# A hybrid diffusion step on one core: opening by token tiles, later turns, another order of the output product

## The chip, the cores and the metric

The kernel runs on one core of a Trainium2 chip. Five engines run side by side and meet at semaphores: TensorE (PE, its weight loads PEld) multiplies, VectorE (DVE) and ScalarE (ACT) read its results from PSUM, GpSimd (POOL) does small vector work, and SyncE (SP) issues most transfers. The metric is the device time of the whole program in microseconds, lower is better: before, 1726.54 us as the median of 3 runs (1725.77 to 1729.07).

## The reference, cut to what matters

Two layers share one shape. 128 context tokens and 512 latent tokens, 640 columns in all, of width 1024:

```python
h = _rms_norm(x, norm1_w) * (1.0 + sc1) + sh1
proj = h @ w_in
q, k, v, rq, rk, rv, gf, gb, fx = jnp.split(proj, split_pts, axis=-1)
attn = _blocked_gqa(q, k_all, v_all)
ret = silu(gf) * _head_group_norm(o_f) + silu(gb) * _head_group_norm(o_b)
four = _fourier_mix(fx)
mixed = jnp.concatenate([attn, ret, four], axis=-1) @ w_out
x = x + g1 * mixed
h2 = _rms_norm(x, norm2_w) * (1.0 + sc2) + sh2
x = x + g2 * _conv_ffn(h2, w_up, conv_w, conv_b, w_down)
```

The six modulation vectors (shift, scale and gain, twice) are `silu(c) @ w_mod + b_mod`, one row for the context and one for the latent tokens. A final norm follows the second layer.

## The kernel before

The stream `x` lies transposed, as 8 tiles of 128 features x 640 tokens. Every large product is done in three passes, high times high, high times low and low times high, with each operand split in two: ScalarE writes the high part (`w_hi`, `act_hi`), VectorE subtracts for the low part (`w_lo`, `act_lo`). A layer's weights come in 48 units of 1 MB, in halves, each unit giving two jobs on TensorE (t = 0 and 1). PSUM is used as four pairs of banks: PA and PB take the jobs by turns, PC and PD the small products beside them. PC and PD are handed out in a fixed order, the lists `C_USE` and `D_USE`: a use waits until the one before it in the list has been read and released (`take`, `give`, `c_free`). Each engine's order is written out by hand; nothing is scheduled.

The opening (lines 638 to 655 on TensorE). All five tiles of token rows land first (`row_in`), then for each of the 8 feature blocks five transposes fill a pair, and VectorE or ScalarE copies it to `x` (`first_copy`). ScalarE squares the rows between its copies (`first_square`), VectorE and GpSimd make the reciprocal root, TensorE spreads it over the partitions (`first_bc`), and VectorE multiplies (`first_normed`). The first shift and scale come in four blocks b from `w_mod`, 2 MB each in `m_first`: `first_products(b)`, ScalarE's copy of the sums (`first_rows_out`), `first_turn(b)` on TensorE, VectorE's bias (`first_bias`). ScalarE then writes a feature tile with shift and scale and its high part (`first_lead`), VectorE the low part (`first_rest`), and the first unit consumes tile by tile (`first_unit`, `blocks_between`).

The projections. Units 0 to 9 are the queries (0, 1), keys and values (2), retention queries, keys and values (`U_RQ`, `U_RK`, `U_RV`), the Fourier columns (`U_FX`), the Fourier table (`U_DFT`) and two gates. j = 2u + t counts the jobs. Beside them the gain rows are accumulated in `mod_ps`, one round r of eight tiles after the other; ScalarE copies the sums (`mod_rows`), `mod_turned(L, r)` turns them into PC on TensorE, and `gains(r)` on VectorE adds the bias and releases PC. `keys_turned(i)` transposes the retention keys into PC, `at_product` makes the decay products that `masked` on VectorE multiplies with masks, and `dft_job(t)` is half of the Fourier transform over positions, whose mirrored part VectorE fills in.

The output product begins with unit 10 (`U_OUT`), one 128-row block k of the mixed features after the other: k = 0 to 3 attention, 4 and 5 retention, 6 and 7 Fourier, in the order of `order`. `mixed_in(k)` holds its waits: `ret_sum`, `four_lo` and `o_ok` tell that a low part is written. `totals(3)` makes the last softmax sums, from which VectorE gets the last attention block.

## Time and profile before

| | |
|---|---|
| median of 3 runs | 1726.54 us |
| the profiled execution's own time | 1725.72 us |
| its span | 1723.9 us |
| TensorE busy | 1665.4 us, 97% |
| VectorE busy | 966.8 us, 56% |
| ScalarE busy | 584.8 us, 34% |
| mean granted TensorE clock | 0.99 |

The span runs from the first to the last instruction of one execution; the own time of that execution is 1.8 us longer. A wait in brackets behind a row is the idle time of that engine before the row, with the instruction or queue that ended it ("DVEq" is the instruction queue of VectorE, a release by the engine's sequencer). A busy share is a mean over the stretch it is given for. The granted clock is 1.00 for 2.4 GHz and 0.50 for 1.2 GHz.

### The profile page before, as it was taken

Reading aid. Unit: us, or ns where it says so; the run is one execution under the profiler, and the core shown is the slowest. Engines: PE = TensorE matmul, PEld = TensorE weight load, DVE = VectorE, ACT = ScalarE, POOL = GpSimd, SP = SyncE. Lnnn points to the kernel's source line nnn. Section 1 sums busy time; section 2 is a strip of 40 time slices with the busy share of each in tenths; the row PEclk is TensorE's granted clock in tenths of the full one; section 3 lists DMA queues with packets and bytes.
Section 4 is the critical chain, followed back from the end, with each engine's and each line's share of the span. In section 5 each row is a group of like instructions: output and inputs, shape, how many; then the busy total and the mean of one; then the engine's idle time right before and its main releaser. Section 6 shows DMA issues by size and latency. Waiting matters only on the chain.

```text
span 1723.9 us, 30642 instructions
## 1 busy us (share of the span) xinstructions
PE 1665.4 (97%) x11869; PEld 1523.0 (88%) x11869; DVE 966.8 (56%) x1450; ACT 584.8 (34%) x1054; POOL 162.5 (9%) x140
## 2 busy tenths in 40 slices
PE   5999999999999999999999989999999999999997
PEld 4888785499999999999988878747999999999997
DVE  4335547857654663466563354686676466436654
ACT  5413235526322331233262312453543233213332
POOL 2010016600000000000001000362000000000000
PEclk9999999999999999999999999999999999999999
DMA  9554501033234223222224643102222322222222
GB/s 319 171 205 147 176 21 56 1 104 104 86 124 126 73 73 123 71 76 73 74 89 145 220 148 107 56 1 67 75 62 65 106 63 82 75 73 74 73 74 74
DMA packets 174340, 169.51 MB, mean 98 GB/s; under 512 B 10382, under 2 KB 160996, under 8 KB 173344
## 3 DMA queue, kind: packets, MB, share of 16 engines
q1 hardware_dynamic: 171456, 159.49, 29.3%
q0 software_dynamic: 2784, 8.65, 1.4%
q8 instruction: 68, 1.11, 0.3%
q14 instruction: 32, 0.26, 0.0%
HBM read 159.71 MB, written 8.39 MB: 98 GB/s over the span
## 4 chain that ended last, share of the span: by engine, by line
PE 83%; DVE 9%; ACT 4%; issue 2%; SPq 1%; DMA 1%; DVEq 0%; POOLq 0%; POOL 0%; ACTq 0%
PE psum L564 83%; DVE mx L2189 1%; ACT w_hi L1451 1%; DMA m_first<-in_w_mod_dram 1%; ACT hf L1750 1%; DVE r_bc L2206 1%; DVE w_lo L1878 0%; DVE nbx L2201 0%; SPq L458 0%; SPq L451 0%; ACT x L1553 0%; DVE act_lo L2175 0%; DVE o_raw L2213 0%; ACT qe L1548 0%; DVE act_lo L2219 0%
## 5 line engine op out<-in xcount | busy, mean ns | idle before, releaser
L564 PE MATMUL psum<-act_hi,w_hi 128*128 128x320 f32 x2048 | 499.1, 313 | 9.2 <-DVE act_lo L2224 4.2
L564 PE MATMUL psum<-act_hi,w_lo 128*128 128x320 f32 x2048 | 490.2, 309 | 0.0
L564 PE MATMUL psum<-act_lo,w_hi 128*128 128x320 f32 x2048 | 489.6, 309 | 0.0
L564 PEld LDWEIGHTS psum<-act_hi,w_hi 128*128 128x128 f32 x2048 | 347.0, 188 | 23.3 <-issue 15.8
L564 PEld LDWEIGHTS psum<-act_lo,w_hi 128*128 128x128 f32 x2048 | 348.4, 188 | 0.0
L564 PEld LDWEIGHTS psum<-act_hi,w_lo 128*128 128x128 f32 x2048 | 348.0, 188 | 0.0
L1878 DVE TENSOR_TENSOR w_lo<-w_stage,w_hi 128x1024 fp32r<-128x1024 f32 x192 | 227.4, 1222 | 36.2 <-ACT w_hi L1451 29.3
L1451 ACT ACTIVATE w_hi<-w_stage 128x1024 fp32r<-128x1024 f32 x186 | 187.1, 1048 | 156.3 <-PE psum L564 133.7
L564 PE MATMUL psum<-g_hi,w_hi 128*128 128x320 f32 x704 | 171.3, 310 | 0.0
L564 PE MATMUL psum<-g_lo,w_hi 128*128 128x320 f32 x704 | 170.6, 309 | 0.0
L564 PE MATMUL psum<-g_hi,w_lo 128*128 128x320 f32 x704 | 170.6, 309 | 0.0
L2512 DVE TENSOR_SCALAR cv<-u_sb,conv_l 128x641 f32<-128x641 f32 x88 | 54.0, 613 | 160.5 <-ACTq L1803 160.2
L2679 POOL TENSOR_TENSOR rstd<-vsum,half 128x10 f32<-128x10 f32 (+1 forms) x18 | 26.4, 1465 | 1143.8 <-DVEq L1872 1143.8
L564 PEld LDWEIGHTS psum<-g_hi,w_hi 128*128 128x128 f32 x704 | 120.1, 188 | 0.9 <-issue 0.8
L564 PEld LDWEIGHTS psum<-g_hi,w_lo 128*128 128x128 f32 x704 | 120.3, 188 | 0.0
L564 PEld LDWEIGHTS psum<-g_lo,w_hi 128*128 128x128 f32 x704 | 120.2, 188 | 0.0
L1799 ACT ACTIVATE u_sb<-psum 128x128 f32<-128x128 f32 x84 | 22.5, 268 | 248.6 <-PE psum L564 247.9
L2363 DVE SCALAR_TENSOR_TENSOR x<-psum,mod,x 128x128 f32 (+2 forms) x96 | 36.3, 433 | 100.7 <-PE psum L564 100.7
L2516 DVE SCALAR_TENSOR_TENSOR cv<-u_sb,conv_l,cv 128x641 f32<-128x641 f32 x88 | 78.1, 888 | 12.3 <-DVE cv L2514 8.3
L2514 DVE SCALAR_TENSOR_TENSOR cv<-u_sb,conv_l,cv 128x641 f32<-128x641 f32 x88 | 78.1, 887 | 12.1 <-DVE cv L2512 6.2
L2671 POOL TENSOR_TENSOR x<-x,pt 128x512 f32<-128x512 f32 x60 | 78.5, 1336 | 21.2 <-ACT pt L1655 21.2
L1809 ACT ACTIVATE g_hi<-gf 128x640 f32 (+1 forms) x44 | 32.5, 739 | 136.5 <-DVE gf L2520 136.5
(277 smaller groups left out, 1956.9 us busy)
## 6 DMA issues: line engine op xcount, KB each, us to landing
w_stage<-in_w_up_dram SPq DMA_DIRECT2D x176, 256.0 KB, 3.7
m_stage<-in_w_mod_dram SPq DMA_DIRECT2D x64, 512.0 KB, 4.5
w_stage<-in_w_down_dram SPq DMA_DIRECT2D x80, 256.0 KB, 3.3
w_stage<-in_w_in_dram SPq DMA_DIRECT2D x72, 256.0 KB, 5.5
m_first<-in_w_mod_dram SPq DMA_DIRECT2D x8, 1024.0 KB, 11.5
w_stage<-in_w_out_dram SPq DMA_DIRECT2D x32, 256.0 KB, 5.5
m_next<-in_w_mod_dram POOLq DMA_DIRECT2D x16, 512.0 KB, 5.2
x_keep<-x SPq DMA_DIRECT2D x2, 2560.0 KB, 11.8
```

Source lines behind the costliest of these rows:

```text
L564: return pe.matmul(out, lhs, rhs, start=start, stop=stop, skip_group_check=True)
L1451: act.activation(w_hi[:, u % 2, 1024 * h:1024 * h + 1024], w_stage[:, h, :], ACT.Copy).then_inc(w_hi_ok, 1)
L1750: ins = act.activation(hf[:, k % 3, lo:hi], tn[:, k % 3, lo:hi], ACT.Identity, bias=mod[:, shift + k, g:g + 1], scale=scale[:, k, g:g + 1])
L1799: act.activation(u_sb[:, t, 1:1 + CTX], psum[:, a, 0:CTX], ACT.Copy)
L1809: act.activation(g_hi[:, 2 * i + s, :], gf[:, :], ACT.Copy).then_inc(g_hi_ok, 1)
L1878: dve.tensor_tensor(w_lo[:, u % 2, cols], w_stage[:, h, :], w_hi[:, u % 2, cols].bitcast(F32), ALU.subtract).then_inc(w_split, 1)
L2363: ins = dve.scalar_tensor_tensor(x[:, m, lo:hi], src, mod[:, gains + m, g:g + 1], x[:, m, lo:hi], ALU.mult, ALU.add)
L2512: chain.link(dve.tensor_scalar(cv[:, t, c1], u_sb[:, t, c1], conv_l[:, 1, bass.ds(tile, 1)], conv_l[:, 3, bass.ds(tile, 1)], ALU.mult, ALU ...
L2514: chain.link(dve.scalar_tensor_tensor(cv[:, t, c1], u_sb[:, t, 0:1 + TOK], conv_l[:, 0, bass.ds(tile, 1)], cv[:, t, c1], ALU.mult, ALU.add))
L2516: tell(dve.scalar_tensor_tensor(cv[:, t, c1], u_sb[:, t, 2:3 + TOK], conv_l[:, 2, bass.ds(tile, 1)], cv[:, t, c1], ALU.mult, ALU.add), cv_ok)
L2671: pool.tensor_tensor(total, pt[:, e, 0, :] if t == 1 else total, pt[:, e, t % 3, :], ALU.add).then_inc(p_added, 1)
L2679: pool.tensor_tensor(dst, vsum[:, at % (2 * NT):at % (2 * NT) + w], half[:, 0:w], ALU.pow).then_inc(rs_ok, 1)
```

## The change

Five things are done. (1) The opening goes by token tiles: each of the five row tiles has its own transfer and semaphore, TensorE transposes one tile after the other (8 blocks each), and the squares follow the landings. Twenty transposes of the identity into PC, which nobody reads, stand behind the late parameters. The spread of the norm comes ahead of the first products; each turn but the first comes one or more tiles of the first unit after its products. (2) The turns of the gain rows 0, 1 and 2 go to other places, with their adds on VectorE and two pairs swapped in `C_USE`. (3) VectorE's masks in the second Fourier step come ahead of the add of gain rows 2. (4) The output product takes its blocks in the order 4, 5, 0, 1, 6, 7, 2, 3, and waits for each retention and Fourier block by itself. (5) VectorE and ScalarE follow the new order in the opening.

```diff
-C_USE = uses("qbc0", "qbc1", "qbc2", "mod0", "qbc3", "kbc", "vt", "sctx", "rkt0", "mod1", "rkt1",
-             "pk0", "pk1", "tcx", "ocx", "at00", "mod2", "at01", "pk2", ...
+C_USE = uses("qbc0", "qbc1", "qbc2", "mod0", "qbc3", "kbc", "vt", "sctx", "mod1", "rkt0", "rkt1",
+             "pk0", "pk1", "tcx", "ocx", "at00", "at01", "mod2", "pk2", ...
...
-            sp.dma_start(rows[:, 0, :], x_prompt[0]).then_inc(row_in, 16)
-            sp.dma_start(rows[:, 1:NT, :], x_sample[0].rearrange("(t p) n -> p t n", p=P)).then_inc(row_in, 16)
+            sp.dma_start(rows[:, 0, :], x_prompt[0]).then_inc(row_in[0], 16)
+            for t in range(1, NT):
+                sp.dma_start(rows[:, t, :], x_sample[0, P * (t - 1):P * t, :]).then_inc(row_in[t], 16)
...
-            first_params(False)
-            pe.wait_ge(row_in, 32)
-            for k in range(KD):
-                if k >= 2:
-                    pe.wait_ge(xt_free[k % 2], k // 2)
-                for t in range(NT):
-                    ins = pe.transpose(pair[k % 2][:, P * t:P * t + P], rows[:, t, P * k:P * k + P], ident)
+            pe.wait_ge(loads, 16)
+            for t in range(NT):
+                if t == 2:
+                    first_params(False)
+                pe.wait_ge(row_in[t], 16)
+                if t >= 2:
+                    pe.wait_ge(xt_free[t % 2], t // 2)
+                for k in range(KD):
+                    ins = pe.transpose(pair[t % 2][:, P * k:P * k + P], rows[:, t, P * k:P * k + P], ident)
                 ins.then_inc(xt_ps, 1)
             first_params(True)
-            pe.wait_ge(silu_ok, 1)
-            first_products(0)
+            for n in range(20):
+                pe.transpose(PC[:, P * (n % 5):P * (n % 5) + P], ident, ident)
             pe.wait_ge(first_rs, 1)
             for t in range(NT):
                 ins = mm(PC[:, P * t:P * t + P], rstd[:, t:t + 1].to_broadcast([P, P]), ident)
             ins.then_inc(first_bc, 1)
+            pe.wait_ge(silu_ok, 1)
+            first_products(0)
             first_turn(0)
             first_products(1)
-            first_turn(1)
...
             def blocks_between(k):
-                if k in (2, 4):
-                    first_products(k // 2 + 1)
-                    first_turn(k // 2 + 1)
+                if k in (1, 3, 4):
+                    first_turn({1: 1, 3: 2, 4: 3}[k])
+                if k in (1, 3):
+                    first_products(2 + k // 2)
...
                     for m, (w, y) in enumerate(((w_hi, fx_hi), (w_hi, fx_lo), (w_lo, fx_hi))):
                         if m == 1 and t == 0:
                             at_product(0, 0)
+                        if m == 2 and t == 1:
+                            mod_turned(L, 2)
...
+                def beside_rv(i):
+                    if i == 3:
+                        mod_turned(L, 1)
...
-                            tile(u, t, between=(lambda: rotate(2 * u + t - 3)) if 3 <= 2 * u + t <= 6 else None)
+                            tile(u, t, between=(lambda: rotate(2 * u + t - 3)) if 3 <= 2 * u + t <= 6 else
+                                 (lambda: mod_turned(L, 0)) if 2 * u + t == 7 else None)
...
-                        if j == 14:
-                            mod_turned(L, 2)
-                        if j == 6:
-                            mod_turned(L, 0)
...
                             keys_turned(0)
-                            mod_turned(L, 1)
...
-                    elif k == 4:
-                        split_wait(L, 2 * U_OUT + 2)
-                        pe.wait_ge(four_lo, 2 * L + 2)
-                        pe.wait_ge(ret_sum, 2 * L + 2)
-                        pe.wait_ge(oc_ok, L + 1)
-                    elif k == 6:
-                        totals(3)
+                    elif k < 6:
+                        if k == 4:
+                            split_wait(L, 2 * U_OUT + 2)
+                            pe.wait_ge(oc_ok, L + 1)
+                        pe.wait_ge(ret_sum, 2 * L + k - 3)
+                    else:
+                        pe.wait_ge(four_lo, 2 * L + k - 5)
+                        if k == 6:
+                            totals(3)
...
-                order = (4, 5, 6, 7, 0, 1, 2, 3)
+                order = (4, 5, 0, 1, 6, 7, 2, 3)
...
-            for k in range(4):
+            for k in range(6):
                 first_normed(k)
             first_bias(0)
-            split(0, 0)
-            for k in range(4, KD):
-                first_normed(k)
+            split_half(0, 0, 0)
             first_rest(0)
+            first_rest(1)
+            split_half(0, 0, 1)
+            first_normed(6)
+            first_normed(7)
             first_bias(1)
...
                         if u == U_DFT:
-                            if t == 0:
+                            if t == 1:
+                                masked(0, 1)
                                 gains(2)
-                            else:
-                                masked(0, 1)
...
+                        if j == 7:
+                            gains(0)
                         if 4 <= j <= 7:
...
+                                if g == 0:
+                                    gains(1)
                             dve.sem_inc(kp_ok, 1)
```

Of the order that the programs give, three places follow; `x2` behind a row counts repeats. First TensorE at the start of the program, up to the first products of a tile (`rows` token rows, `rstd` the norm's spread, `m_first` modulation weights, `hf` their sums), before:

```order
L601 MATMUL psum<-const,prm_rows 128x32
L601 MATMUL psum<-const,bmod_rows 128x96
L644 MATMUL psum<-const,rows 128x128 x40
L601 MATMUL psum<-const,prm_rows 128x60
L601 MATMUL psum<-const,conv_rows 128x44 x8
L564 MATMUL psum<-m_first,silu_c 32x256 x16
L564 MATMUL psum<-const,rstd 128x128 x5
L564 MATMUL psum<-const,hf 128x2 x4
L564 MATMUL psum<-m_first,silu_c 32x256 x16
L564 MATMUL psum<-const,hf 128x2 x4
L564 MATMUL psum<-act_hi,w_hi 128x320 x2
```

and now:

```order
L646 MATMUL psum<-const,rows 128x128 x16
L601 MATMUL psum<-const,prm_rows 128x32
L601 MATMUL psum<-const,bmod_rows 128x96
L646 MATMUL psum<-const,rows 128x128 x24
L601 MATMUL psum<-const,prm_rows 128x60
L601 MATMUL psum<-const,conv_rows 128x44 x8
L650 MATMUL psum<-const 128x128 x20
L565 MATMUL psum<-const,rstd 128x128 x5
L565 MATMUL psum<-m_first,silu_c 32x256 x16
L565 MATMUL psum<-const,hf 128x2 x4
L565 MATMUL psum<-m_first,silu_c 32x256 x16
L565 MATMUL psum<-act_hi,w_hi 128x320 x2
```

Two tiles of rows now stand ahead of the parameters, the twenty transposes ahead of the spread, the products behind it, and the second turn (`hf`) behind the first matmuls of the unit. Second, TensorE in the Fourier jobs (`fx` the Fourier columns, `rqT,rkT` a decay product, `mod_rows` the gain rows, `m_stage` a tile of gain weights), before:

```order
L564 MATMUL psum<-m_stage,silu_c 32x256 x8
L612 MATMUL psum<-const,mod_rows 128x128 x2
L564 MATMUL psum<-rqT,rkT 128x128 x5
L564 MATMUL psum<-w_hi,fx_hi 128x512 x4
L564 MATMUL psum<-w_hi,fx_lo 128x512 x4
L564 MATMUL psum<-w_lo,fx_hi 128x512 x4
L564 MATMUL psum<-const,fx_hi 128x128
```

and now:

```order
L565 MATMUL psum<-m_stage,silu_c 32x256 x8
L565 MATMUL psum<-rqT,rkT 128x128 x5
L565 MATMUL psum<-w_hi,fx_hi 128x512 x4
L565 MATMUL psum<-w_hi,fx_lo 128x512 x4
L612 MATMUL psum<-const,mod_rows 128x128 x2
L565 MATMUL psum<-w_lo,fx_hi 128x512 x4
L565 MATMUL psum<-const,fx_hi 128x128
```

The turn has moved behind two thirds of the second job. Third, VectorE over the same jobs (`w_lo` the split of the next weights, `mod` the gains' add, `dft_y` and `gate` the mirrored parts, `x<-psum,const` the masks), before:

```order
L1878 TENSOR_TENSOR w_lo<-w_stage,w_hi 128x1024 x2
L1910 TENSOR_TENSOR mod<-psum,prm 128x16
L2048 COPY dft_y<-dft_y 128x255
L2049 TENSOR_SCALAR dft_y<-dft_y 128x255
L2048 COPY gate<-gate 128x63
L2049 TENSOR_SCALAR gate<-gate 128x63
L2022 TENSOR_TENSOR x<-psum,const 128x640 x2
```

and now:

```order
L1886 TENSOR_TENSOR w_lo<-w_stage,w_hi 128x1024 x2
L2061 COPY dft_y<-dft_y 128x255
L2062 TENSOR_SCALAR dft_y<-dft_y 128x255
L2061 COPY gate<-gate 128x63
L2062 TENSOR_SCALAR gate<-gate 128x63
L2036 TENSOR_TENSOR x<-psum,const 128x640 x2
L1918 TENSOR_TENSOR mod<-psum,prm 128x16
```

The gains' add now stands behind the masks.

## Rows read from the trace of the kernel before

**Rows 1.** The page, part 1: busy us, share of the span, instructions.
```profile
PE 1665.4 (97%) x11869; PEld 1523.0 (88%) x11869; DVE 966.8 (56%) x1450; ACT 584.8 (34%) x1054; POOL 162.5 (9%) x140
```

**Rows 2.** TensorE's waits: released by: us in total, times, longest.
```profile
PE psum L612 <- DVE rkT L2110: 7.9, 2, 4.0
...
PE psum L564 <- DVEq L1872: 6.6, 7, 2.3
...
PE psum L564 <- DMA m_first<-in_w_mod_dram: 4.7, 1, 4.7
...
PE psum L564 <- DVE act_lo L2224: 4.2, 2, 2.1
...
PE psum L564 <- ACT hf L1489: 2.4, 4, 0.7
...
PE psum L612 <- DVEq L1872: 2.1, 2, 1.1
```

**Rows 3.** Timeline, opening: start, us, engine, line, operation [idle before <-releaser].
```profile
11.12 2.00 PEld L644 LDWEIGHTS psum<-const,rows 128*128 128x128 f32 x10 [2.03 <-DMA rows<-in_x_sample_dram]
...
15.49 1.07 PEld L644 LDWEIGHTS psum<-const,rows 128*128 128x128 f32 x10 [0.66 <-DVEq L1872]
...
22.45 3.02 DVE L1928 TENSOR_TENSOR xn<-x,psum 128x640 f32<-128x640 f32 x4 [1.89 <-PE psum L564]
...
28.44 3.28 PE L564 MATMUL psum<-m_first,silu_c 128*32 128x256 f32 x32 [4.71 <-DMA m_first<-in_w_mod_dram]
...
39.77 1.05 PE L564 MATMUL psum<-const,hf 128*128 128x2 f32 x8 [0.72 <-ACT hf L1489]
...
52.64 0.82 DVE L1945 TENSOR_TENSOR act_lo<-xn,act_hi 128x640 fp32r<-128x640 f32 x1 [1.03 <-ACT act_hi L1499]
```

**Rows 4.** TensorE by stretch: length, busy, granted clock, DMA share, GB/s.
```profile
164.00:168.00 4.00, 3.76 (x19) 0.57 0.02 4
...
195.00:202.00 7.00, 7.00 (x22) 0.51 0.54 182
...
336.00:340.00 4.00, 1.87 (x12) 1.00 0.00 0
...
1035.00:1039.00 4.00, 4.00 (x13) 0.61 0.85 299
```

**Rows 5.** Timeline, key transposes and retention values, layer 0.
```profile
159.52 0.77 PE L882 MATMUL psum<-const,rk 128*128 128x128 f32 x5
...
160.68 1.22 DVE L2104 SCALAR_TENSOR_TENSOR rv<-rv_sum,psum 128x1024 f32<-128x1024 f32 x1
...
164.24 0.58 PE L612 MATMUL psum<-const,mod_rows 128*128 128x128 f32 x2 [3.95 <-DVE rkT L2110]
```

**Rows 6.** Timeline, Fourier jobs of layer 0.
```profile
191.69 0.44 PE L612 MATMUL psum<-const,mod_rows 128*128 128x128 f32 x2
...
191.83 2.36 DVE L1878 TENSOR_TENSOR w_lo<-w_stage,w_hi 128x1024 fp32r<-128x1024 f32 x2
...
194.39 1.91 PE L564 MATMUL psum<-rqT,rkT 64*128 64x128 f32 x10 [2.25 <-DVEq L1872]
...
196.34 1.56 DVE L2022 TENSOR_TENSOR x<-psum,const 128x640 f32<-128x640 f32 x2 [1.02 <-PE psum L564]
...
202.23 1.07 PE L564 MATMUL psum<-m_stage,silu_c 128*32 128x256 f32 x16
```

**Rows 7.** Timeline, Fourier jobs of layer 1.
```profile
1030.36 0.44 PE L612 MATMUL psum<-const,mod_rows 128*128 128x128 f32 x2
...
1039.36 1.07 PE L564 MATMUL psum<-m_stage,silu_c 128*32 128x256 f32 x16
```

**Rows 8.** Timeline, start of the output product, layer 0.
```profile
339.16 0.53 PE L564 MATMUL psum<-act_hi,w_hi 128*128 128x320 f32 x2 [2.13 <-DVE act_lo L2224]
...
342.84 1.08 PE L564 MATMUL psum<-x,const 128*64 128x512 f32 x4
...
348.69 0.69 DVE L2219 TENSOR_TENSOR act_lo<-o_raw,act_hi 128x512 fp32r<-128x512 f32 x1
```

## What the change does to the time, worked out ahead

> **What bounds the kernel now.** The page comes first: TensorE is busy 97% of the span, VectorE 56% [rows 1]. So the time is TensorE's own instructions, its idle time, and the stretches in which it ran at the lower of its two clock levels. The second view is the list of TensorE's waits [rows 2]: the reader is to see that five of its six rows belong to places that the diff touches. The third is the granted clock of four stretches [rows 4], where 0.5 is 1.2 GHz and 1.0 is 2.4 GHz. Last come the timelines of four places: the opening [rows 3], the step from the retention values to the Fourier columns [rows 5], the two Fourier jobs [rows 6, 7] and the start of the output product [rows 8]. After that start TensorE hardly waits until the next layer, so a microsecond saved earlier is saved at the end.
>
> The sums are made against the profiled execution: span 1723.9 us, own time 1725.72 us, 0.8 below the median of the runs, 1726.54.
>
> **The opening.** TensorE waits 4.7 us until the second pair of modulation weights lands, at 28.44 [rows 2, 3]. Nothing ahead of that sets the end unless it grows past it, and the change moves the same bytes through the same queue. What follows does set the end. Now each block of products is followed at once by its turn, which waits for ScalarE's copy of the sums: 4 waits, 2.4 us, the longest 0.7 [rows 2], [0.72 <-ACT hf] at 39.77 [rows 3]. The first, before 28.44, is hidden; three cost 2.1 us together. After the change matmuls of the first unit, or another block of products, stand between products and turn, so these three waits go. Late next is VectorE's last low part: it begins at 52.64 now, and in the new order about 2.0 earlier, since ScalarE's leads then follow one another. Taken: 2.0 us saved.
>
> The front part has two prices to bound. By tiles, the squares begin when the first of five row tiles lands and not after the last (11.1), so I expect the norm's spread some 3 us earlier than now. Against it stand the twenty unread transposes. The row transposes' weight loads took 2.00 us for ten at first and 1.07 for ten later [rows 3], so twenty cost 2.1 to 4.0 us. In the bad case the spread is not earlier and they delay it by 4.0: VectorE starts at 26.5 instead of 22.45 [rows 3]. Six products of 3.02/4 = 0.76, about 0.7 of bias, half of 2.36 for a half split [rows 6] and 0.82 for the low part put the first operand at 33.7. TensorE wants it at 28.44 + 3.28 = 31.7 [rows 3], so the bad case costs 2.0 and the opening gains nothing. In the good case the products at 28.44 run at the upper level: 3.28 halves, and 1.6 more is saved. Ends: 0 and 3.6; I take 2.0, since what I expect of the spread leaves some 4 us of slack.
>
> What the transposes do to the pace is where a rule speaks against the change. The forty row transposes alone brought the loads from 0.20 to 0.107 us each [rows 3], with no other matmul between. The Trainium skill, TensorE: Matmul & The Clock Gate (Part 4: PE-mode transpose), says that transposes do not count as activity for the clock, so twenty of them could not hold it up. The trace disagrees. By the rule they would take 4.0 us, the spread and the first products would run at half rate, and the opening would gain 1.0 instead of 2.0.
>
> **The turn of the first gain rows.** It waits 1.1 us in each layer for a release on VectorE's queue: 2.1, 2 times [rows 2]. It moves into the middle of the next tile, some 3.5 us of matmuls later, and VectorE's add behind it moves too; that queue was idle there. Saved: 2.1 us in both layers.
>
> **The turn of the second gain rows.** TensorE ends the key transposes at 160.3, then waits 3.95 until VectorE has copied them, and only then turns the rows, at 164.24 [rows 5]. The turn moves ahead, into the retention values' job, its add between VectorE's two key halves. The next job does not start at 160.3 for that: its buffer is freed by VectorE's centred values, which start at 160.68 and take 1.22 [rows 5], plus 0.24 for the release and about 0.3 for the inserted add: 162.4. Its first matmul was at 164.4. Saved: 2.0 per layer, 4.0 in both. A wait of about 1.7 stays.
>
> **The clock behind it.** Behind the 3.95 us wait the granted clock was 0.57 over 164 to 168 [rows 4]: 4.00 x 0.43 = 1.7 us lost. Layer 1 lost the same. With a wait of 1.7 I first count both as saved: 3.4 us.
>
> **The Fourier jobs.** Now the third turn stands between the two jobs, and the decay product behind it waits 2.25 us [rows 6], because the turn's add stands behind VectorE's split. Then the clock is 0.51 for 7 us [rows 4]: 3.4 us lost. From the turn to the block after the second job it is 202.23 - 191.69 = 10.5 us [rows 6], of which 10.5 - 2.25 - 3.4 = 4.9 is work. After the change the decay product runs at once and the turn sits before the last third of the second job. There it needs the buffer that VectorE's masks free: the split ends at 194.19, some 0.9 of copies, masks of 1.56 [rows 6] and 0.24 put that at 196.9, 5.2 after the start. TensorE arrives after 2.9 and waits about 2.3. Turn, last third and context part are 2.0 more. New length 7.2: saved 3.3 in layer 0. In layer 1 the length is 1039.36 - 1030.36 = 9.0 [rows 7]: saved 1.8. Together 5.1. The wait does not vanish; it gets a new owner, and what goes is the half clock and 1.4 us of VectorE's path.
>
> **The output product.** TensorE waits 2.1 us per layer, 4.2 in all, for the Fourier columns' low parts [rows 2, 8]. With retention and two attention blocks first these are wanted 7 us later, when they are long done. Saved: 4.2. The price: the last sums come after four blocks instead of two. Two blocks took 339.16 to 342.84 [rows 8], so they start 3.5 - 2.1 = 1.4 later than now, and the last attention block's low part, 348.69 + 0.69 [rows 8], is ready at 350.8. TensorE wants it after seven blocks of 1.8, the sums and four half blocks, at 353.9. It stays hidden with 3 us to spare; without that cover it would cost up to 1.4 per layer. The second reload of the residual waits for the same sums and has longer cover.
>
> **Clock lost anew.** Four shorter waits remain: 1.7 twice, 2.3 twice. The trace bounds them from both sides: behind 2.25 the clock fell in both layers (0.51, 0.61), behind 2.1 before the output product it stayed at 1.00 [rows 4], twice. A fall costs 1.7. I take one of the two at 2.3 and a third of a fall for each at 1.7: 1.7 + 1.0 = 2.7 us given back. Ends: 0 and 6.8.
>
> Sum: 2.0 + 2.1 + 4.0 + 3.4 + 5.1 + 4.2 - 2.7 = 18.1. 1725.7 - 18.1 = 1707.6; with the 0.8 to the median, 1708.4.
>
> **Rivals.**
> All covered: no new wait costs the clock and the products at 28.44 run fast, 22.4 saved, 1704. For it: the two 2.1 us waits without a fall. Against it: TensorE still idles some 5 us ahead of 28.44, as now.
> Falls return: each of the four waits is followed by a fall and the opening gains nothing, 20.8 - 2.0 - 6.8 = 12.0 saved, 1714.5. For it: 0.51 and 0.61 behind 2.25. Against it: around the 1.7 us waits stand dense matmuls of 128 rows.
> The change doesn't do what it says: VectorE's releases come later by what TensorE gains, the waits stay as long as they were, 1725. Against it: VectorE itself waits for TensorE at 196.34 [1.02 <-PE] [rows 6].
> Slower: VectorE's queue, from the retention values to the output product, is the true bound. Then all TensorE gains there is given back, and what the change puts on that queue is paid: the adds between the key halves 0.3, the add that waits within the second Fourier job about 0.6, the later sums 1.4, 2.3 per layer and 4.6 in both, 1731. It decides from the point at which VectorE has no idle time left between 160 and 204; the idle time before its masks and its 56% [rows 1] speak against it.
>
> **How the numbers follow.** The forecast gets 0.65, all covered 0.15, falls return 0.13, the waits stay 0.03, slower 0.04. The first three are faster: 0.93; within 0.2% (about what a measurement of this kernel can tell from no change) 0.03; slower 0.04. The range goes from the all covered case, 1703.5, to a little past falls return, 1715.5.
>
> **What would show it.** Right: TensorE's wait for the key copies gone and one of about 1.7 for the centred values in its place; the granted clock near 1.0 behind it; second Fourier job ended 7 to 8 us after the first one's weight rows; no wait for the Fourier low parts; unit 0 ending 2 us earlier. Wrong: waits for VectorE of the old size at new lines, the second modulation weights landing well after 28.4, or a stretch at the lower level behind each remaining wait.

## The result, and the profile after

The changed kernel takes 1703.04 us as the median of 4 runs (1702.50 to 1703.91), the kernel before 1726.42 in the same comparison; the ratio is 0.9862, with the interval 0.9845 to 0.9879. The profiled execution has a span of 1700.9 us against 1723.9, an own time of 1702.79, and a mean granted clock of 0.994 against 0.990. Forecast were 1708.4 us and a range from 1703.5: the direction was right, the saving of 23 us larger than the 18.1 forecast, and the time lies 0.5 us below the range.

The page after, part 1, answers to [rows 1]: TensorE is busy 5.5 us less and idle 17.5 us less.

```profile
PE 1659.9 (98%) x11889; PEld 1521.9 (89%) x11889; DVE 965.8 (57%) x1449; ACT 586.8 (34%) x1053; POOL 162.6 (10%) x140
```

TensorE's waits after (released by: us in total, times, longest):

```profile
PE psum L565 <- DVEq L1880: 6.2, 7, 2.1
...
PE psum L565 <- DMA m_first<-in_w_mod_dram: 5.5, 2, 5.0
...
PE psum L612 <- DVEq L1880: 2.9, 2, 1.4
```

Against [rows 2], the waits for the key copies (7.9) and for the Fourier low parts (4.2) are gone. The second has no successor; in place of the first, the `DVEq` row holds a new wait at the Fourier columns, 2.0 us per layer. The row of `L612` is now the turn of gain rows 2 inside the second Fourier job: 1.4 us per layer.

Granted clock (length, busy, granted clock, DMA share, GB/s) behind three of the four remaining waits and at the output product's start (the fourth wait, in layer 1, stands with the shift at the end of the experiments), and then in the attention of both layers:

```profile
160.00:164.00 4.00, 3.69 (x31) 1.00 0.37 150
189.00:196.00 7.00, 5.58 (x69) 1.00 0.84 272
326.00:330.00 4.00, 4.00 (x23) 1.00 0.00 0
1015.00:1022.00 7.00, 5.57 (x40) 1.00 0.88 294
258.00:262.00 4.00, 3.95 (x12) 0.57 0.00 0
1086.00:1092.00 6.00, 5.67 (x20) 0.72 0.13 44
```

Behind the new waits it is 1.00, where [rows 4] had 0.57, 0.51 and 0.61. In the attention it fell once per layer; before it fell not at all in layer 0 and twice in layer 1 (0.57 over 1106 to 1110, 0.72 over 1146 to 1152).

The split by place comes from aligning both timelines on TensorE's instructions, one profile of each kernel. The last column is what the stretch above the line gave.

| start of | before | after | ahead by | gained |
|---|---|---|---|---|
| first gain tiles, layer 0 | 63.49 | 62.33 | 1.16 | 1.2 opening |
| gain tiles behind the turn of rows 0 | 118.96 | 116.73 | 2.23 | 1.1 turn of rows 0 |
| first matmul of the Fourier columns | 164.47 | 160.31 | 4.16 | 1.9 turn of rows 1 |
| gain tiles in that job | 172.38 | 166.79 | 5.59 | 1.4 clock behind it |
| gain tiles behind the second Fourier job | 202.23 | 192.68 | 9.55 | 4.0 Fourier jobs |
| score product in the attention | 268.78 | 260.14 | 8.64 | -0.9 clock |
| output product | 339.16 | 328.11 | 11.05 | 2.4 output product |
| first gain tiles, layer 1 | 902.18 | 891.17 | 11.01 | 0.0 |
| gain tiles behind the turn of rows 0 | 957.66 | 945.57 | 12.09 | 1.1 turn of rows 0 |
| gain tiles in the Fourier columns' job | 1011.05 | 995.63 | 15.42 | 3.3 turn of rows 1, clock |
| gain tiles behind the second Fourier job | 1039.36 | 1021.53 | 17.83 | 2.4 Fourier jobs |
| score product in the attention | 1151.14 | 1131.05 | 20.09 | 2.3 clock |
| output product | 1179.32 | 1157.01 | 22.31 | 2.2 output product |
| end | 1723.9 | 1700.9 | 23.0 | 0.7 the rest |

### The profile page after: what moved, and what is told of

The parts are those of the page before. It is cut to its first block, busy times and chain, and to the rows that moved or that the text cites. A ratio compares the mean times of both kernels' runs of the same rounds, so it can differ in the third digit from the quotient of the medians.

```text
span 1700.9 us, 30687 instructions
## 1 busy us (share of the span) xinstructions
PE 1659.9 (98%) x11889; PEld 1521.9 (89%) x11889; DVE 965.8 (57%) x1449; ACT 586.8 (34%) x1053; POOL 162.6 (10%) x140
## 4 chain that ended last, share of the span: by engine, by line
PE 84%; DVE 7%; ACT 3%; issue 2%; DMA 1%; SPq 1%; DVEq 0%; POOLq 0%; POOL 0%; ACTq 0%
PE psum L565 84%; DMA m_first<-in_w_mod_dram 1%; DVE mx L2202 1%; ACT w_hi L1458 1%; ACT hf L1758 1%; DVE w_lo L1886 1%; SPq L459 0%; DVE nbx L2214 0%; DVE x L2036 0%; ACT x L1561 0%; DVE act_lo L2188 0%; ACT qe L1556 0%; SPq L452 0%; DVE mx L2042 0%; DVE kp L2107 0%
```

## The experiments

In all of them the kernel before ran beside the variant: medians of 1728.46, 1729.52 and 1730.73 us in the three groups below, which ran on three chips. Executions of one kernel lie up to 9 us apart, and their time goes with their mean granted clock: those of the kernel before reach from 1723.06 at 0.992 to 1731.87 at 0.986. The product of span and mean clock is steadier (1704.0 to 1708.5, mean 1705.5, 1706.6 and 1706.5 in the three groups; rounding in the clock's third digit is worth up to 0.9 us). It is called the time at full clock below; for the changed kernel it is 1690.2. It is a rough measure: it counts half of every stretch at the lower level as lost, also where TensorE was waiting or lost less than that, so a difference of a few us in it can be clock too. Where that matters, stages are compared from one group of gain tiles to a later one.

### Group 1: the parts alone, and one part undone

**The opening alone** (both row transfers by tile, the order of tiles, the twenty transposes, the later turns):

```diff
-            pe.wait_ge(row_in, 32)
-            for k in range(KD):
+            for t in range(NT):
...
+                pe.wait_ge(row_in[t], 16)
...
+            for n in range(20):
+                pe.transpose(PC[:, P * (n % 5):P * (n % 5) + P], ident, ident)
```

> The kernel before with the new opening alone, the twenty transposes among it. Stage theory (a stage saves alone what it saves in the changed kernel): the opening saved 1.2 us there, so about 1725.2, and the granted clock falls behind the same waits as before. Rival, clock by place (whether the clock falls behind a wait hangs on where in time the wait lies): the shift of about 1 us changes which of the falls happen, and the time is off the stage's sum by 1 us or more either way, between 1723 and 1727.

Measured: 1721.11 us (7 runs), ratio 0.9946 to 0.9974, time at full clock 1702.6. The stage gave 1.5 us in the profile, near the 1.2 expected of it; the whole is 7 us faster, more than either theory said. At full clock it is 2.9 of them; the rest of the 7 is granted clock, and I could not tie all of it to a place.

**The turns alone** (gain rows 0, 1, 2 and their adds, the masks' order, `C_USE`):

```diff
-C_USE = uses(... "sctx", "rkt0", "mod1", "rkt1", ... "at00", "mod2", "at01", ...
+C_USE = uses(... "sctx", "mod1", "rkt0", "rkt1", ... "at00", "at01", "mod2", ...
...
+                        if m == 2 and t == 1:
+                            mod_turned(L, 2)
```

> The kernel before with the moved turns alone (gain rows 0, 1 and 2, with their adds, the masks' order and the order of uses). Stage theory: 2 x 1.06 for gain rows 0, 2 x 3.35 for gain rows 1 with the clock behind it, 3.96 + 2.41 for the Fourier jobs, 15.2 us in all: about 1711.2, no stretch at the lower level behind the remaining waits of 2.0 and 1.4 us. Rival, clock by place: one or more of these four waits is followed by a fall of 1 to 2 us again, 1712.5 to 1715.

Measured: 1714.81 us, ratio 0.9903 to 0.9946, time at full clock 1697.4. Against the kernel before beside it 13.7 us are saved, where the stage theory had 15.2 and the rival 11.4 to 13.9. The four waits are there (2.0 and 1.4 us in each layer). One of them, the 2.0 in layer 1, was followed by a fall (0.72 over 994 to 1000), the other three not; two more falls came in layer 0's attention. The rival that the clock goes by place fits better.

**The output product alone:**

```diff
-                order = (4, 5, 6, 7, 0, 1, 2, 3)
+                order = (4, 5, 0, 1, 6, 7, 2, 3)
```

> The kernel before with the other order of the output product alone. Stage theory: 2.4 us in the first layer and 2.2 in the second, 4.6 in all: about 1721.8, TensorE's wait for the Fourier low parts gone and no new wait before the last attention block. Rival, the later last sums cost up to 1.4 per layer: 1723 to 1724.6. Rival, clock by place: 1 us or more off 1721.8 by a fall in the second layer's attention that comes or goes.

Measured: 1723.70 us (10 runs, 1718.48 to 1726.67), ratio 0.9954 to 0.9983, time at full clock 1701.9, 3.6 less. The 4.8 us saved in time are the stage theory's 4.6. The wait for the Fourier low parts is gone and nothing waits in its place.

The three times at full clock are 2.9 + 8.1 + 3.6 = 14.6 us below the kernel before, the whole change 15 to 16: by this measure the parts add up to within about 1 us. The rest of its 23 us is clock that is not lost.

**The Fourier part undone in the changed kernel** (with the two uses of PC swapped back):

```diff
...
-                        if m == 2 and t == 1:
-                            mod_turned(L, 2)
...
+                        if j == 14:
+                            mod_turned(L, 2)
...
-                            if t == 1:
-                                masked(0, 1)
+                            if t == 0:
                                 gains(2)
+                            else:
+                                masked(0, 1)
```

> The changed kernel with the turn of gain rows 2 put back between the two Fourier jobs, its add ahead of the masks. The wait of about 2.25 us in the second job returns in both layers. Theory that the wait's length brings the fall: granted clock 0.5 to 0.6 over some 7 us behind it in both layers, the whole 6.4 us of that stage lost again: about 1709.4. Rival, clock by place: the same wait now lies elsewhere in time and need not be followed by a fall; the stage then costs only 4.9 + 2.25 - 6.6 = 0.6 us more per layer: about 1704.2, or 1706 with a fall in one layer.

Measured: 1708.26 us, nearer to the first theory. The old wait is back in both layers, and behind it the clock fell in both:

```profile
183.96 1.07 PE L565 MATMUL psum<-m_stage,silu_c 128*32 128x256 f32 x16
...
187.66 1.88 PE L565 MATMUL psum<-rqT,rkT 64*128 64x128 f32 x10 [2.26 <-DVEq L1880]
...
193.94 1.07 PE L565 MATMUL psum<-m_stage,silu_c 128*32 128x256 f32 x16
```

```profile
188.00:192.00 4.00, 4.00 (x16) 0.57 0.98 335
1020.00:1026.00 6.00, 5.55 (x22) 0.72 0.77 276
```

With the kernel before and the two others that keep this wait, a fall followed it 8 times out of 8. From gain tiles to gain tiles the stage takes 9.98 us in both layers, against 7.58 in the changed kernel (185.10 to 192.68): 2.4 per layer, 1.7 of them clock. It is not the whole 6.4, as the fall in layer 0 of the kernel before was twice as long. The run is 5.2 us above the changed kernel's 1703.04. In the profiles, 4.8 apart, this stage is 4.8 of it; a fall behind the 2.0 us wait at the Fourier columns of layer 1 (0.57 over 990 to 994), which the edit does not touch, adds 1.5, and a shorter opening takes off 1.1. So a fall follows this wait wherever it lay; whether its length brings the fall, or the narrow products around it, no run separates.

### Group 2: the opening's wait for weights

**The changed kernel again, without edit:**

> The changed kernel once more, on the chip of its three variants below. In the runs so far one kernel's executions lie up to 8 us apart, and the mean granted clock of an execution goes with its time. If that is the place of the clock's falls, span times mean clock stays at 1690 (1 us either way) while the time moves: between 1702 and 1707, median about 1704.5. If the changed kernel is free of that, the median is 1703.0 again within 0.5.

Measured: 1703.04 us (1701.31 to 1704.55), time at full clock 1691.0. Its falls between the opening and the end lie where they lay, within 2 us (256 to 262, 1086 to 1092). The miss is no accident of one comparison.

**Without the twenty transposes:**

```diff
-            for n in range(20):
-                pe.transpose(PC[:, P * (n % 5):P * (n % 5) + P], ident, ident)
```

> The changed kernel without the twenty unread transposes. Theory that they are hidden by the wait for the second modulation weights (29.13): the norm's spread starts some 1.6 us earlier (17.6 and not 19.20), VectorE with it, and nothing behind 29.13 moves: the time is that of the changed kernel within 1 us. Theory that they hold the clock up for the products: without them the first products run at half rate, 3.6 and not 1.9 us, still ahead of 29.13, so again no change in time, but the row differs. Rival, the spread's delay is paid: 1.6 us faster.

Measured: 1703.22 us, the same. Timeline of TensorE (start, us, line, operation [idle before <-releaser]):

```profile
17.17 2.50 PE L565 MATMUL psum<-const,rstd 128*128 128x128 f32 x10 [1.78 <-POOL rstd L2663]
19.60 2.35 PE L565 MATMUL psum<-m_first,silu_c 128*32 128x256 f32 x32
...
27.39 3.56 PE L565 MATMUL psum<-m_first,silu_c 128*32 128x256 f32 x32 [3.66 <-DMA m_first<-in_w_mod_dram]
```

The spread runs 2.0 us earlier, but at half rate (2.50 against 1.28 us behind the transposes), and the first products partly too (2.35 against 1.93). All of it ends ahead of the weights' landing at 27.39, so the transposes neither cost nor gain anything that can be measured.

**36 unread transposes, or 18 unread matmuls, in the wait for the second weights:**

```diff
             first_turn(0)
+            pe.wait_ge(xt_free[0], 3)
+            pe.wait_ge(xt_free[1], 2)
+            for n in range(36):
+                pe.transpose(pair[n % 2][:, P * (n % 8):P * (n % 8) + P], ident, ident)
             first_products(1)
```

(and `mm(pair[n % 2][...], ident, ident)`, 18 times, in the other).

> The changed kernel with 36 unread transposes of the identity (36 instructions) in TensorE's wait for the second modulation weights, between the first turn and the second products. If transposes count as activity for the clock: they take about 4.7 us at 0.131 each, the clock stays at its upper level, the second products take 1.93 and not 3.64 us, 1.7 us faster than the changed kernel in the opening. If they don't count: they end up at 0.2 us each, run past the landing of the weights by up to 2 us, and the second products stay at 3.6: 0 to 2 us slower in the opening.

> The same with 18 unread matmuls of the identity by itself, also 36 instructions and about 4.6 us at the upper level. Both theories: matmuls count as activity, the clock stays up, the second products take 1.93 us, 1.7 us faster than the changed kernel in the opening. If this one gains and the transposes don't, the kind of instruction decides; if neither gains, the clock's level at the landing is not set by what TensorE does ahead of it.

Measured: 1703.61 and 1703.89 us, no gain in time. First the transposes, then the matmuls:

```profile
23.46 4.13 PE L661 MATMUL psum<-const 128*128 128x128 f32 x36
29.83 2.52 PE L565 MATMUL psum<-m_first,silu_c 128*32 128x256 f32 x32 [2.23 <-DMA m_first<-in_w_mod_dram]
```

```profile
23.15 4.26 PE L565 MATMUL psum<-const 128*128 128x128 f32 x36
28.88 1.93 PE L565 MATMUL psum<-m_first,silu_c 128*32 128x256 f32 x32 [1.46 <-DMA m_first<-in_w_mod_dram]
```

Behind the matmuls the second products run at 1.93, as forecast; behind the transposes, with a longer wait (the weights landed later), at 2.52 instead of 3.64. Both kinds of instruction ran at the upper level themselves. Whether the kind matters for what follows stays open, as the waits differ, 2.23 and 1.46. With the matmuls most of the 1.7 us won there is spent: the third block's weights land at 34.82 and TensorE waits 1.26 for them. The equal times do not show that the opening gains nothing. With the matmuls the first gain tiles start at 61.13 us, against 62.33 and 61.71 in the two profiles of the changed kernel; and in both variants the clock also fell behind the 2.0 us wait at the Fourier columns of layer 0 (0.59 and 0.58 over 160 to 164), where it stayed at 1.00 there. At full clock the two are 1694.5 and 1693.3, above the changed kernel at the same time: there the wait for the weights passes partly at the lower level, and the measure counts that as lost.

### Group 3: the two waits that stayed, and a shift

**The turn of gain rows 2 behind the second Fourier job:**

```diff
-                        if m == 2 and t == 1:
-                            mod_turned(L, 2)
...
                     ins.then_inc(job_done, 1)
+                    if t == 1:
+                        mod_turned(L, 2)
```

> The changed kernel with the turn of gain rows 2 behind the second Fourier job instead of ahead of its last third. TensorE waits there 1.42 us in both layers for VectorE's masks (189.55 to 190.97 in layer 0); behind the job it arrives 1.7 us later. Theory that this wait is a pure loss: it goes in both layers, 2 x 1.4 = 2.8 us faster than the changed kernel, 1700.2. Rival, VectorE's queue is the bound there: the add of the gain rows, now later, holds back the mirrored parts, and the wait comes back at the mixing of the Fourier columns: 1703.

Measured: 1699.34 us. The wait of 1.4 is gone in both layers and nothing waits in its place. The profile has no fall between 40 and 1680 us, where the changed kernel has two; that is the likely source of the 0.9 us beyond the 2.8 expected.

**VectorE's second key group behind the centred values:**

```diff
-                            for g in range(2):
-                                rows_ = slice(HD * g, HD * g + HD)
...
+                def keys_padded(g):
+                    rows_ = slice(HD * g, HD * g + HD)
...
+                            keys_padded(0)
+                            gains(1)
+                        if j == 11:
+                            keys_padded(1)
+                            dve.sem_inc(kp_ok, 1)
+                            dve.wait_ge(c_done, NC * L + C_USE["rkt0"] + 1)
+                            dve.tensor_copy(rkT[:, 0, :], PC[:, 0:TOK]).then_inc(c_free, 1)
...
```

(`keys_padded(g)` holds the lines of the loop over the two groups.)

> The changed kernel with VectorE's preparation of the second key group put behind the centred values (its first part stays ahead), and its first copy of the transposed retention keys ahead of the last centred values. Theory that the 2.04 us wait at the Fourier columns is VectorE's queue, not its arithmetic: the centred values begin at about 153.9 and not 157.6, the wait goes in both layers, 4.1 us, and with it the falls that followed it in 5 of 14 cases of the runs so far (1.7 each, 1.2 in the mean): 1698 to 1699. Rival, the wait moves on: the peaks of the scores or the second key transposes wait for the later preparation, 1702 to 1703.

Measured: 1697.52 us. The 2.0 us wait is gone in both layers; about 0.5 of it returns at the second key transposes. This profile, too, has no fall between 40 and 1680 us.

**Both edits:**

> Both of these edits together. Theory that the two waits are independent losses: 2.8 + 4.1 + about 1 of falls, 1695 to 1696, and span times mean clock 7 us lower than the changed kernel's 1690.5. Rival, either gives way to a wait of VectorE's: 1699 or more.

Measured: 1696.20 us (5 runs, 1693.92 to 1697.36), ratio to the kernel before 0.9786 to 0.9821, time at full clock 1684.9. It beats both kernels. VectorE and then TensorE at the Fourier columns of layer 0, and TensorE's waits:

```profile
154.81 1.22 DVE L2124 SCALAR_TENSOR_TENSOR rv<-rv_sum,psum 128x1024 f32<-128x1024 f32 x1
...
159.11 0.95 DVE L2058 TENSOR_TENSOR kp<-k,k_hi 64x768 fp32r<-64x768 f32 x1
160.22 0.82 DVE L2115 COPY rkT<-psum 128x640 f32<-128x640 f32 x1
```

```profile
156.99 0.76 PE L888 MATMUL psum<-const,rk 128*128 128x128 f32 x5
...
161.10 0.77 PE L888 MATMUL psum<-const,rk 128*128 128x128 f32 x5 [0.48 <-DVE rkT L2115]
```

```profile
...
PE psum L565 <- DMA m_first<-in_w_mod_dram: 4.3, 1, 4.3
PE psum L565 <- DVEq L1880: 1.7, 3, 1.0
...
PE psum L888 <- DVE rkT L2115: 1.0, 2, 0.5
```

The centred values start at 154.81, 4.1 us earlier than in the changed kernel, and TensorE goes on without the wait; 0.48 comes back at the second key transposes, which wait for the key copy at 160.22. From gain tiles to gain tiles both stages keep what they gain alone. The one that holds the start of the Fourier columns takes 8.68 us here and 8.67 with the keys' edit alone, against 10.29 in the changed kernel; the second Fourier job takes 6.21 here and with the turn's edit alone, against 7.58. Layer 1 gives the same to 0.01, so the two waits are independent losses of 1.6 and 1.4 us per layer, 6.0 in all. The time at full clock gives 5.3 for both edits, but no gain (1690.4) and 1.4 (1688.8) for the single ones, so it does not measure these parts.

**A shift of all that follows the opening:**

```diff
             pe.wait_ge(xt_free[1], 2)
+            for n in range(12):
+                mm(pair[n % 2][:, P * (n % 8):P * (n % 8) + P], ident, ident)
             first_unit(0, blocks_between)
```

> The changed kernel with 12 unread matmuls of the identity (24 instructions, 3.1 us) ahead of the first unit; all behind it is the same and lies some 2.6 to 3.1 us later. Theory that the clock's falls belong to instructions: they come where the changed kernel has them (early in the attention of both layers, 258 and 1088 there, and nowhere else between 40 and 1690), the time is 1703.0 + 2.6 to 3.1 = 1705.6 to 1706.1. Rival, clock by place in time: falls appear behind other waits, or go, and the interior's loss is 0 to 7 us instead of 3.4; the mean granted clock differs and the time is off by as much.

Measured: 1705.84 us. The wait at the Fourier columns is 2.04 us, as in the changed kernel, and lies 2 us later:

```profile
162.31 0.38 PE L565 MATMUL psum<-w_hi,act_hi 128*128 128x256 f32 x1 [2.04 <-DVEq L1882]
```

The granted clock behind it in both layers, and then the same place in the changed kernel's layer 1:

```profile
162.00:168.00 6.00, 5.69 (x35) 0.72 0.22 87
992.00:998.00 6.00, 5.32 (x33) 0.72 0.28 111
```

```profile
988.00:994.00 6.00, 4.84 (x41) 1.00 0.36 138
```

The same wait of the same length is followed by a fall in both layers here and in neither there, and the fall in layer 1's attention is gone. So the time is the first theory's by luck: the falls came as the rival had it, and what they cost and gave back came out even. Over the nine profiles that have this wait (two each), the clock fell behind it in 7 of 18 cases; behind the 1.4 us wait in the second Fourier job in 0 of 16; behind the 2.1 us wait ahead of the output product in 0 of 6; behind the 3.95 us wait for the key copies in 6 of 6. Length alone does not order these, 2.13 never and 2.04 at times. At the Fourier columns the same instructions are followed by a fall or not. The time from the start of the span does not decide that alone either: with the 36 transposes of group 2 the wait in layer 0 ends at 160.31, as in the changed kernel, and the clock falls:

```profile
160.31 0.39 PE L565 MATMUL psum<-w_hi,act_hi 128*128 128x256 f32 x1 [2.04 <-DVEq L1882]
```

```profile
160.00:164.00 4.00, 3.69 (x19) 0.59 0.33 129
```

What decides it stays open.

A fall does not cost the same everywhere. At this wait it costs 1.5 us: the stage takes 10.27 to 10.29 us from gain tiles to gain tiles without a fall and 11.73 to 11.83 with one. In the attention one costs 0.8 us and two cost 2.6: from the gain tiles behind the second Fourier job to the output product it is 134.7 us in both layers without a fall (the run without the twenty transposes), 135.4 to 135.6 with one (the changed kernel, both layers) and 137.3 with two (layer 0 of the run with the 18 matmuls).

## Why the forecast missed, by its own steps

**Opening: 2.0 forecast, 1.2 measured.**

```profile
15.29 4.07 PE L650 MATMUL psum<-const 128*128 128x128 f32 x20
19.20 1.28 PE L565 MATMUL psum<-const,rstd 128*128 128x128 f32 x10
20.41 1.93 PE L565 MATMUL psum<-m_first,silu_c 128*32 128x256 f32 x32
...
29.13 3.64 PE L565 MATMUL psum<-m_first,silu_c 128*32 128x256 f32 x32 [5.02 <-DMA m_first<-in_w_mod_dram]
```

```profile
20.52 4.48 DVE L1936 TENSOR_TENSOR xn<-x,psum 128x640 f32<-128x640 f32 x6 [3.08 <-PE psum L565]
...
51.47 0.83 DVE L1953 TENSOR_TENSOR act_lo<-xn,act_hi 128x640 fp32r<-128x640 f32 x1 [1.04 <-ACT act_hi L1507]
```

The three waits for ScalarE's sums went as forecast, and the last low part starts at 51.47 instead of 52.64. But the second weights landed 0.7 later here, 29.13, and a wait of 0.5 us for the fourth block is new. VectorE starts on the spread at 20.52, 1.9 us earlier than in [rows 3] and not 3: the late parameters come only at 14.61, and the twenty transposes ran at their high price, 4.07 us. I had taken that price for the bad case with a start at 26.5; it cost nothing that shows, as all that it delays still ended ahead of the weights' landing.

The 1.2 is one pair of profiles, however, and not a firm miss. The old opening reached its first gain tiles at 63.49, 64.09 and 66.20 us in its three profiles (the kernel before, the turns alone, the output product alone), the new one at 61.22 to 62.33 in the seven that have it unedited, and the profile of the result is the latest of these. Their means lie 2.9 us apart, so the 2.0 is not refuted by the pair.

On the transposes the trace still speaks for their counting as activity. Over ten profiles with the twenty they took 2.40 us in six, 3.50 in one and 4.06 or 4.07 in three; in these three nothing else ran from 15.1 on until the pace rose, and the spread behind them took 1.28, against 2.50 without them. The rule of the Trainium skill, TensorE: Matmul & The Clock Gate (Part 4: PE-mode transpose), that they do not count as busy in the same way, is not what these rows show. The 4.0 us for the twenty came out all the same in the profile of the result, as the clock fell at their start (0.50 over 16 to 19), but the spread and the first products behind them ran at the full rate. The 1.0 for the opening by that rule was set down without its working; it is nearer to the 1.2 than my 2.0, but the other profiles do not bear it out.

**Turn of rows 0: 2.1 forecast, 2.1 measured.**

**Turn of rows 1: 4.0 forecast, 3.8 measured; the clock behind it, 3.4 and 2.9.** (In layer 1 only the sum of the two was read, 3.3, and split as in layer 0.) The mechanism was as described:

```profile
150.44 0.38 PE L612 MATMUL psum<-const,mod_rows 128*128 128x128 f32 x2
...
157.50 0.77 PE L888 MATMUL psum<-const,rk 128*128 128x128 f32 x5
160.31 0.39 PE L565 MATMUL psum<-w_hi,act_hi 128*128 128x256 f32 x1 [2.04 <-DVEq L1880]
```

```profile
158.88 1.22 DVE L2119 SCALAR_TENSOR_TENSOR rv<-rv_sum,psum 128x1024 f32<-128x1024 f32 x1
```

The turn stands at 150.44 in the retention values' job, and the wait is VectorE's centred values, 2.04 instead of the 1.7 forecast. They start only 1.8 earlier than in [rows 5], while TensorE's key transposes stand 2.0 earlier, for VectorE is still at the keys and has the inserted add. Putting the second key group behind them removes the wait, which shows that it was VectorE's queue.

**Fourier jobs: 5.1 forecast, 6.4 measured.** TensorE, then VectorE, then TensorE in layer 1:

```profile
185.10 1.07 PE L565 MATMUL psum<-m_stage,silu_c 128*32 128x256 f32 x16
186.10 1.38 PE L565 MATMUL psum<-rqT,rkT 64*128 64x128 f32 x10
...
190.97 0.41 PE L612 MATMUL psum<-const,mod_rows 128*128 128x128 f32 x2 [1.42 <-DVEq L1880]
...
192.68 1.07 PE L565 MATMUL psum<-m_stage,silu_c 128*32 128x256 f32 x16
```

```profile
186.23 2.36 DVE L1886 TENSOR_TENSOR w_lo<-w_stage,w_hi 128x1024 fp32r<-128x1024 f32 x2
...
189.12 1.54 DVE L2036 TENSOR_TENSOR x<-psum,const 128x640 f32<-128x640 f32 x2
```

```profile
1014.94 1.38 PE L565 MATMUL psum<-rqT,rkT 64*128 64x128 f32 x10
...
1019.82 0.41 PE L612 MATMUL psum<-const,mod_rows 128*128 128x128 f32 x2 [1.43 <-DVEq L1880]
...
1021.53 1.07 PE L565 MATMUL psum<-m_stage,silu_c 128*32 128x256 f32 x16
```

The length from the decay product to the gain tiles is 6.58 in both layers, against the 7.2 forecast: the masks end at 190.7 and the turn starts 4.9 after the decay product and not 5.2, TensorE arrives there 0.5 later than I added up, so the wait is 1.42 and not 2.3, and what follows the wait takes 1.7 and not 2.0.

**Output product: 4.2 forecast, 4.6 measured.** The product starts without a wait, and the last low part comes with time to spare:

```profile
328.11 0.56 PE L565 MATMUL psum<-act_hi,w_hi 128*128 128x320 f32 x2
...
335.34 1.08 PE L565 MATMUL psum<-x,const 128*64 128x512 f32 x4
```

```profile
341.19 0.69 DVE L2232 TENSOR_TENSOR act_lo<-o_raw,act_hi 128x512 fp32r<-128x512 f32 x1
```

**Clock lost anew: 2.7 forecast, 0 measured. This is the step that failed.** It counted half a fall for each wait of 2.3 and a third for each of 1.7. The first kind came out at 1.4 us, behind which the clock fell in none of 16 cases: that 1.7 should not have been counted. The second came out at 2.04, where 7 in 18 is close to the third assumed; the changed kernel's two waits lie where none fell, in both of its profiles. So half of the term was wrong, the price of a fall on a wait of 2.3 that measured 1.42 and was never followed by one, and the other half was a fair chance that luck brought to nothing.

**What had no term: 1.3 + 0.7.** The change moved the attention in time, and of the falls there layer 0 got one (-0.9), layer 1 lost the second of two (+2.3). I had taken the clock outside the edited places as fixed and given no term for it. The last 0.7 is spread over the end of layer 1.

The sum: -0.8 + 0.0 - 0.2 - 0.5 + 1.3 + 0.4 + 2.7 + 1.3 + 0.7 = 4.9, which is 23.0 - 18.1. Without the failed term the forecast is 1705.7, inside the range and 2.7 above the measured time. The range's lower end, 1703.5, was the all-covered case (1704.1 by its own sum) and left little room for the Fourier jobs' 1.3 and the attention's 1.3 beside it. Of the signs named as right, unit 0 came out 1.2 and not 2 us earlier, the wait of 1.7 stood at 2.04, and the others came true. Of the rivals, "all covered" (22.4 saved) came nearest, by its clock and not by its opening; "falls return" and the bound by VectorE's queue fell.

## What to carry to other kernels

Count a saving in two sums, work and waits at full clock, which added up over the parts here to about 1 us (14.6 of 15 to 16 us), and clock, which did not: a fall cost 1.5 us behind the wait at the Fourier columns and 0.8 as the only one of an attention, and a shift can make falls come or go in places that the change doesn't touch. Give a short wait its chance of a fall from all waits of that size and kind, and widen the range by the falls of the unedited stretches. When a wait ends on a queue that has something else ahead of it, look for what that queue could do later: the two waits that this change left went with moves of a few lines, 7 us.

## What the runs showed of the hardware

Executions of one unchanged kernel differ by up to 9 us with the mean granted clock (0.986 to 0.992), at a time at full clock of 1704.0 to 1708.5. The same 2.04 us wait was followed by a fall of the granted clock in both layers when it lay 2.0 and 3.5 us later, and in neither without the shift; in another run it ended at the same 160.31 us as without the shift, and the clock fell. A fall cost 1.5 us there, and 0.8 in the attention, where two cost 2.6. Twenty transposes of 128x128 took 2.40 us in some profiles and 4.07 in others, with the same instructions ahead of them on TensorE. The landing of the second modulation weights, on the same queue with the same bytes, was anywhere from 27.39 to 29.83 us over the profiles of the new opening.
